# The short tile third of five in both layers, and layer 1's MLP pieces cast into the ring

### What is the reference?

```python
def _trunk(h, segs, states, p):                      # DEPTH = 2, D_MODEL = 1024, D_FF = 4096
    for layer in range(DEPTH):
        j = layer // 2
        if layer % 2 == 0:
            mixed, (a1, a2, a3, a4) = _even_mixer(h, segs, (ssd[j], ssd_conv[j], rg[j], rg_conv[j]), p, j)
        else:
            mixed, (a5, a6) = _odd_mixer(h, segs, (gla[j], hgrn[j]), p, j, layer)
        h = _layer_norm(ALPHA * h + mixed, p['ln1_g'][layer], p['ln1_b'][layer])
        h = _layer_norm(ALPHA * h + _sq_relu_mlp(h, p['mlp_w1'][layer], p['mlp_w2'][layer]),
                        p['ln2_g'][layer], p['ln2_b'][layer])
...
    h_p = jnp.concatenate([meta, x_prompt], axis=1)              # (8, 16 + 2048, 1024)
    h_p, (...) = _trunk(h_p, (N_META, x_prompt.shape[1]), _zero_states(...), p)
    y_prompt = h_p[:, N_META:]
    y_sample, (...) = _trunk(x_sample, (x_sample.shape[1],), (state_ssd, ..., state_hgrn), p)
```

### Which lines change?

The tile of 144 tokens becomes the third of each layer (passes 2 and 7). It now holds prompt tokens 1024 to 1039 of the 2064 and the samples; all sums stay the same. The prompt's states must therefore be carried out of it into the tiles behind, and the final prompt states leave from passes 4 and 9 (`cp`, `fo`). The small and the large passes lay their mixer buffers out differently in the same rooms: a pass of the other kind waits, at `fresh`, for the end of the mixer before it. That was so ahead of passes 4, 5 and 9 and is now so ahead of passes 2, 3, 5, 7 and 8. The 32 MLP pieces of layer 1 are no longer cast from DRAM to DRAM in layer 0 and read back in pass 5: pass 5 casts them straight into the ring and stores them (`df`, `sf`), as pass 0 does with its own. The lists of all engines are new.

```diff
-WIDTH = [512, 512, 512, 512, 144] * 2
+WIDTH = [512, 512, 144, 512, 512] * 2
-LASTS = (4, 9)
+SMALL_SSD, SMALL_GLA = 2, 7
+LASTS = (SMALL_SSD, SMALL_GLA)
...
+def same_rooms(p):
+
+    return 0 < p < 5 and p not in LASTS and p - 1 not in LASTS
...
-STORED_F = [q for q in range(F_PIECES)]
+STORED_F = [p * F_PIECES + q for p in (0, 5) for q in range(F_PIECES)]
...
-    if kind in ("dm", "df", "sm", "sf"):
+    if kind in ("dm", "sm"):
         return [0]
-    if kind in ("wm", "wf"):
+    if kind in ("df", "sf"):
+        return [0, 5]
+    if kind == "wf":
+        return [1, 2, 3, 4, 6, 7, 8, 9]
+    if kind == "wm":
         return [1, 2, 3, 4, 5, 6, 7, 8, 9]
...
     if kind == "wc":
-        return i < C_PIECES + F_PIECES
+        return i < C_PIECES
...
         def fresh(w, p):
...
-            elif p == 4:
+            elif p in (SMALL_SSD, SMALL_SSD + 1, 5):
                 for nm in ("t1", "y0", "y1"):
-                    w.wait_ge(*at("pool_rg2", 3, 3, nm))
...
+                    w.wait_ge(*at("pool_rg2", p - 1, 3, nm))
+                w.wait_ge(*at("dve_rg2", p - 1, 3, "c0"))
+                w.wait_ge(*at("dve_rg2", p - 1, 3, "c1"))
+                w.wait_ge(*at("dve_s2", p - 1, 7, "c"))
+                if p == SMALL_SSD + 1:
+                    w.wait_ge(*at("dve_sv", SMALL_SSD, 7, "d"))
+                    for s, v in state_done(SMALL_SSD, 8):
+                        w.wait_ge(s, v)
+                    w.wait_ge(sem["fins"], 32)
...
+            elif p in (SMALL_GLA, SMALL_GLA + 1):
+                w.wait_ge(*at("dve_c5", p - 1, 11, "y"))
+                w.wait_ge(*at("dve_c3", p - 1, 11, "s"))
+                if p == SMALL_GLA + 1:
+                    w.wait_ge(*at("dve_su", SMALL_GLA, 15, "d"))
+                    for s, v in state_done(SMALL_GLA, 16):
+                        w.wait_ge(s, v)
...
-                        w.wait_ge(*(stored_f(i) if p < 5 else cast_done(C_PIECES + i)))
+                        w.wait_ge(*stored_f(i if p < 5 else 5 * F_PIECES + i))
...
                 elif kind == "df":
-                    g, piece = p * F_PIECES + i, FIRST["b"] + i
+                    g, piece = p * F_PIECES + i, FIRST["b" if p < 5 else "d"] + i
...
-                    elif 0 < p < 4:
+                    elif same_rooms(p):
```

More of the change, by code:

```diff
@@ L215 @@
[L215 to L218, removed]
@@ new lines @@
+c0b.1.v1 c2.1.k c3.0.u0 c3.0.u c0a.2.q c0b.1.v0 c0b.0.g1 c0b.1.g1 c0b.0.g0 c0b.1.g0 c3.1.u0 c3.1.u c2.1.s c4.0.o0 c4.0.o c0a.2.k c0b.2.v1 c5.0
+c0b.2.v0 c0a.3.q c0b.3.v1 c0b.3.v0 p1.0 p1.1 p1.2 c4.1.o0 c4.1.o p1.3 c5.1 p1.4 p1.5 c2.2.s p1.6 c2.2.k p1.7 p1.8 p1.9 c0a.3.k c3.2.u0 p1.10 c3.2.u
+p1.11 p1.12 c0a.4.k p1.13 c0b.2.g0 c2.3.k p1.14 c2.3.s p1.15 c3.3.u0 c3.3.u c0b.2.g1 c4.2.o0 c4.2.o p2.0 c5.2 p2.1 c0b.3.g0 c2.4.k p2.2 c0b.4.v0
+c0b.3.g1 c4.3.o0 c4.3.o c3.4 c0a.4.q c0a.5.k c5.3 p2.3 c0b.5.v0 c0b.4.g0 p2.4 c0a.5.q c2.4.s c0a.6.k c2.5.k c4.4 c0b.5.g0 c2.5.s c5.4 c0a.6.q c3.5
@@ new lines @@
+c5.10 su.14.c c3.10 lsf.7.x su.14.d c3.11 c4.11 su.15.a su.15.b c5.11 su.15.c su.15.d lr.0 op.0 op.1 op.2 op.3 op.4 lsm.0 lsm.1.s lsm.1.x lsm.3.x
+lsm.2 lsm.3.s lsm.4 c0a.0.gk c0a.1.gk c0a.2.gk op.5 op.6 op.7 lsm.5.s c0a.3.gk lsm.6 lsm.5.x c0a.0.k lsm.7.s lsm.7.x c0b.0.v0 c0b.0.g1 c0a.1.k
+c0b.0.g0 c2.0.k c0a.0.q c0a.1.q c0b.0.v1 c0b.1.v0 c0b.1.v1 c2.1.k c0b.1.g0 c3.0.u0 c3.0.u c0b.1.g1 p1.0 p1.1 c0a.2.q p1.2 p1.3 p1.4 p1.5 p1.6 p1.7
+c2.0.s c0a.2.k c2.1.s c4.0.o0 c4.0.o c0b.2.v1 p1.8 p1.9 p1.10 p1.11 c5.0 p1.12 p1.13 c0a.3.k c0b.2.g0 c0b.2.v0 c0b.2.g1 c3.1.u0 c3.1.u c0b.3.v1
@@ new lines @@
+c0b.3.v0 p1.14 p1.15 c2.2.s c2.2.k c0a.3.q c3.2.u0 c3.2.u c2.3.k c4.1.o0 c4.1.o c0b.3.g1 c5.1 c2.3.s c0b.3.g0 c0a.4.q c0a.4.k p2.0 p2.1 c0b.4.v0
+c3.3.u0 c3.3.u p2.2 c4.2.o0 c4.2.o c0a.5.k c0a.5.q c5.2 c2.4.k c2.4.s p2.3 c0a.6.k p2.4 c0b.5.v0 p2.5 c4.3.o0 c4.3.o c3.4 c0b.4.g0 c5.3 c0a.6.q
+c0b.6.v0 c2.5.s c0b.5.g0 c2.5.k p1.16 p1.17 p1.18 p1.19 c4.4 c3.5 p2.6 c5.4 p2.7 c0a.7.k p1.20 p1.21 c0a.7.q c2.6.k c2.6.s p1.22 p1.23 p1.24 c3.6
+p1.25 c4.5 p1.26 c0b.7.v0 p1.27 c5.5 p1.28 c0b.6.g0 p1.29 p1.30 c0a.8.k p1.31 c0a.8.q c2.7.k c2.7.s c0b.7.g0 c0a.9.k c3.7 c0a.9.q c4.6 c0b.8.g0
@@ new lines @@
+lsf.3.s p2.15 lsf.4 lsf.5.s op.0 lsf.6 lsf.7.x lsf.7.s op.1 op.2 op.3 op.4 op.5 lsm.1.x op.6 op.7 lsm.3.x lsm.0 lsm.1.s lsm.5.x lsm.2 lsm.3.s lsm.7.x
+lsm.4 lsm.5.s lsm.6 lsm.7.s p1.0 p1.1 p1.2 p1.3 p1.4 p1.5 p1.6 p1.7 p1.8 p1.9 p1.10 p1.11 p1.12 p1.13 p1.14 p1.15 p2.0 p2.1 p2.2 p2.3 p2.4 p2.5 p2.6
+p1.16 p1.17 p1.18 p2.7 p1.19 p1.20 p1.21 p1.22 p1.23 p1.24 p1.25 p1.26 p1.27 p1.28 p1.29 p1.30 p1.31 p2.8 p2.9 lsf.0 p2.10 lsf.1.x lsf.1.s p2.11 lsf.2
+p2.12 lsf.3.x lsf.3.s p2.13 p2.14 p2.15 lsf.4 lsf.5.x lsf.5.s lsf.6 lsf.7.s lsf.7.x
@@ new lines @@
+z.6 s2.5.b0 s1.6.d0 s1.6.d1 s2.5.b s2.6.eb s2.6.b0 gn.1.q0 sl.10 cv.12 s1.7.d0 s1.7.d1 gn.1.q1 s2.7.eb sl.11 cv.13 z.7 rg1.0.e0 s2.6.b s2.7.b0
+rg1.0.e1 s2.7.b rg1.1.e0 gn.1.q2 cv.14 rg1.0.r0 rg1.0.i0 rg1.0.q0 rg1.1.e1 cv.15 rg1.0.i1 rg1.0.r1 gn.1.q rg1.0.q1 rg1.0.l0 gn.1.x cv.16 cv.17
+rg1.0.w0 rg1.0.l1 rg1.1.r0 rg1.1.r1 rg1.1.i1 cv.18 rg1.1.i0 rg1.1.q1 rg1.1.q0 cv.19 rg1.0.w rg1.2.i0 rg1.1.l1 rg1.1.l0 rg1.1.w rg1.1.w0 rg1.2.e1
+rg1.2.r0 rg1.2.i1 rg1.2.r1 rg1.2.e0 rg1.2.q0 rg1.2.q1 rg1.3.r1 rg1.3.i1 rg1.3.r0 rg1.3.e1 rg1.3.i0 rg1.2.l0 rg1.3.q1 rg1.2.l1 rg1.2.w0 rg1.2.w
@@ new lines @@
+rg1.1.e0 cv.14 gn.1.q rg1.1.e1 rg1.0.r0 gn.1.x rg1.0.q0 p1.18 p1.19.r p1.20 p1.19.s rg1.0.i1 p1.21.r cv.15 p1.21.s rg1.0.r1 rg1.0.l0 rg1.0.q1 cv.16
+rg1.0.i0 rg1.1.r0 cv.17 rg1.1.i0 rg1.1.r1 rg1.1.i1 p1.22 p1.23.r p1.24 rg1.1.q1 p1.25.r p1.23.s rg1.0.l1 p1.26 rg1.0.w rg1.1.l1 rg1.1.q0 rg1.1.w
+rg1.0.w0 p1.27.r p1.25.s cv.18 cv.19 p1.28 p1.27.s rg1.2.e1 p1.29.r p1.30 p1.29.s rg1.1.l0 p1.31.r rg1.1.w0 p1.31.s rg1.3.e1 rg1.2.r1 rg1.2.i1
+rg1.2.r0 rg1.2.i0 rg1.2.e0 rg1.2.q1 rg1.2.q0 lsf.0 rg1.3.r0 lsf.1 rg1.2.l1 rg1.3.q0 rg1.2.w lsf.2 rg1.2.l0 rg1.3.e0 rg1.3.r1 rg1.3.i1 rg1.3.q1
@@ L623, in passes_of @@
     if kind in ("bm", "sv", "ci", "co"):
+        return [SMALL_SSD]
+    if kind == "cp":
         return [4]
-    if kind in ("su", "fo"):
+    if kind == "fo":
         return [9]
+    if kind == "su":
+        return [SMALL_GLA]
     if kind in ("sx", "si", "so"):
-        return [4, 9]
+        return [SMALL_SSD, SMALL_GLA]
     if kind in ("dt", "dt2", "cv", "sl", "z", "bt", "cb", "s1", "s2", "s3", "gn", "rg1", "rg2"):
@@ L772, in build @@
     ssd_s = dout("ssd_s", [8, 128, 2048])
-    tail_o = dout("tail_o", [128, 1020])
-    rg_o = dout("rg_o", [128, 136])
+    tail_s = dout("tail_s", [128, 960])
+    tail_p = dout("tail_p", [128, 60])
+    rg_s = dout("rg_s", [128, 128])
+    rg_p = dout("rg_p", [128, 8])
     gla_p = dout("gla_p", [128, 1024])
@@ L786, in build @@
         sem = {key: ctx.enter_context(nc.semaphore(key)) for key in sorted(total)}
-        for nm in (["hbx", "h0", "h1", "consts", "wdt", "cb", "wax", "small1", "cst", "fin"] + ["wm%d" % j for j in range(RM)] + ["wf%d" % j for j in range(RF)]
+        for nm in (["hbx", "h0", "h1", "consts", "wdt", "cb", "wax", "small1", "cst", "fins", "fin"] + ["wm%d" % j for j in range(RM)] + ["wf%d" % j for j in range(RF)]
                    + ["xm%d" % j for j in range(RM)] + ["xf%d" % j for j in range(RF)] + ["sm%d" % j for j in range(RM)] + ["sf%d" % j for j in range(RF)] + ["wc%d" % j for j in range(NCAST)] + ["hs%d" % j for j in range(5)] + ["ys0", "ys1"]
@@ L1102, in back @@
                 return p, i - k
-            return (p - 1, 12 + i - k) if p > 5 else None
+            return (p - 1, 12 + i - k) if p > 5 and p not in LASTS and p - 1 not in LASTS else None
         def sp_program(e):
@@ L1138, in sp_program @@
                         w.wait_ge(sem["hs%d" % (p - 2)], 16)
+                        if p == SMALL_SSD + 2:
+                            for s, v in state_done(SMALL_SSD, 8):
+                                w.wait_ge(s, v)
                     else:
                         w.wait_ge(sem["ys%d" % (p % 2)], 16 * ((p - 7) // 2 + 1))
+                        if p == SMALL_GLA + 2:
+                            for s, v in state_done(SMALL_GLA, 16):
+                                w.wait_ge(s, v)
                     if p >= 5:
                         w.wait_ge(sem["hs%d" % (p - 5)], 16)
-                    if p == 6:
-                        for s, v in state_done(4, 8):
-                            w.wait_ge(s, v)
                     e.dma_start(out=h32[p % 2][:, 0:8 * WIDTH[p]], in_=hin_of(p)).then_inc(sem["h%d" % (p % 2)], 16)
@@ L1161, in sp_program @@
                     elif i == 0:
-                        w.wait_ge(*((sem["hs2"], 16) if p == 4 else (sem["ys1"], 32)))
-                    e.dma_start(out=V["Sn"][i % 2][:, :], in_=st_ssd[i] if p == 4 else st_gh[i]).then_inc(sem["si%d" % (i % 2)], 16)
+                        w.wait_ge(*((sem["hs%d" % (SMALL_SSD - 2)], 16) if p == SMALL_SSD else (sem["ys1"], 16)))
```

(58 more changed lines are left out.)

781 lines of the change are left out of this document (374 added, 407 removed), and 29 rows, old and new, of the table BANKS.

### What did one profiled run look like?

How to read it: one execution, slowest core, us unless ns; L and a number is a source line. 1 busy time by engine, 2 the same in 40 slices (tenths; PEclk the granted TensorE clock), 3 DMA queues, 4 the chain that set the end, 5 groups by cost and what they waited for, 6 DMA issues and landing times.

```text
span 2599.9 us, 51201 instructions; the slowest of 8 cores (2570.8 to 2600.1 us)
## 1 busy us (share of the span) xinstructions
PE 2321.9 (89%) x14844; PEld 1233.3 (47%) x14844; DVE 1814.8 (70%) x3323; ACT 1602.7 (62%) x2913; POOL 807.2 (31%) x1010
## 2 busy tenths in 40 slices
PE   5757898999888999799999999999999999979976
PEld 2423443444334544345566555545554555445555
DVE  5986997687668777976697556666567666666562
ACT  3474665454866476437699567657586686566652
POOL 2363245222443244443222102120122011165540
PEclk8878999999999999699999999999999999989988
DMA  8766699999899999888647743444444534588987
GB/s 163 184 144 179 137 192 188 199 214 180 174 240 169 212 196 228 243 243 270 190 153 244 250 140 138 140 144 163 143 152 136 191 140 128 162 280 287 303 274 236
DMA packets 123421, 503.78 MB, mean 194 GB/s; under 512 B 13824, under 2 KB 14352, under 8 KB 113936
## 3 DMA queue, kind: packets, MB, share of 16 engines
q1 hardware_dynamic: 101808, 420.04, 50.4%
q0 software_dynamic: 21344, 80.48, 21.7%
HBM read 505.24 MB, written 111.35 MB: 237 GB/s over the span
## 4 chain that ended last, share of the span: by engine, by line
PE 53%; DVE 16%; DMA 13%; issue 9%; ACT 5%; POOL 3%; DVEq 1%; SPq 0%; ACTq 0%; POOLq 0%
PE bank L1199 53%; DMA wf_s<-wbf 6%; DVE xc L1970 4%; DVE h L1970 2%; DMA wm_s<-wbf 1%; DMA hbx_s<-hin 1%; DVE xc L1967 1%; ACT L1544 1%; DMA gh_s<-Sng 1%; DVE h L1962 1%; DMA hbx_s<-hsp 1%; DVE Sx L1970 1%; DMA wm_s<-wts 1%; DMA Sng<-st_gh 1%; DVEq L715 1%
## 5 line engine op out<-in xcount | busy, mean ns | idle before, releaser
L1199 PE MATMUL bank<-hbx_s,wm_s 128*128 128x512 bf16 (+1 forms) x3040 | 625.7, 355 | 38.3 <-DMA wm_s<-wts 24.7
L1199 PE MATMUL bank<-hbm_s,wf_s 128*128 128x512 bf16 (+1 forms) x2560 | 519.8, 357 | 41.7 <-DMA wf_s<-wbf 18.6
L1199 PE MATMUL bank<-hid_s,wf_s 128*128 128x512 bf16 (+1 forms) x2560 | 502.8, 352 | 17.9 <-DMA wf_s<-wbf 11.4
L1199 PEld LDWEIGHTS bank<-hbx_s,wm_s 128*128 128x128 bf16 x3040 | 280.0, 100 | 315.3 <-issue 62.0
L1544 ACT ACT_TABLE_LOAD x266 | 341.3, 1283 | 68.8 <-PE bank L1199 33.3
L1199 PEld LDWEIGHTS bank<-hbm_s,wf_s 128*128 128x128 bf16 x2560 | 235.7, 101 | 277.7 <-issue 65.7
L1199 PEld LDWEIGHTS bank<-hid_s,wf_s 128*128 128x128 bf16 x2560 | 232.3, 99 | 257.0 <-issue 35.6
L1199 PE MATMUL bank<-yT_s,wm_s 128*128 128x512 bf16 (+1 forms) x1280 | 253.5, 358 | 29.4 <-POOL yT_s L2383 23.8
L1546 ACT ACTIVATE rl<-bank 128x512 f32<-128x512 f32 (+1 forms) x320 | 165.8, 533 | 180.9 <-PE bank L1199 168.9
L1962 DVE TENSOR_TENSOR hid_s<-bank,rl 128x512 bf16<-128x512 f32 (+1 forms) x256 | 147.4, 591 | 143.0 <-ACT rl L1546 139.8
L1970 DVE SCALAR_TENSOR_TENSOR xc<-u,pcol_s,xc 128x512 f32<-128x512 f32 (+2 forms) x288 | 190.5, 661 | 31.6 <-DVE xc L1970 1.4
(11 more groups left out here) (270 smaller groups left out, 4025.7 us busy)
## 6 DMA issues: line engine op xcount, KB each, us to landing
wf_s<-wbf SPq DMA_DIRECT2D x288, 512.0 KB, 6.2
wm_s<-wbf SPq DMA_DIRECT2D x284, 512.0 KB, 6.2
wbf<-wts POOLq DMA_DIRECT2D x68, 512.0 KB, 16.2
wf_s<-wts POOLq DMA_DIRECT2D x32, 512.0 KB, 11.8
wbf<-wf_s SPq DMA_DIRECT2D x32, 512.0 KB, 11.5
wm_s<-wts POOLq DMA_DIRECT2D x26, 512.0 KB, 10.3
wbf<-wm_s SPq DMA_DIRECT2D x26, 512.0 KB, 9.2
h<-hin SPq DMA_DIRECT2D x4, 2048.0 KB, 12.3
```

The costliest lines, as they stand in the source:

```text
L1199: return e.matmul(out, lhsT=lhsT, rhs=rhs, start=start, stop=stop)
```

### What were the times without the change?

| | |
|---|---|
| time, median of 3 | 2607.87 us (2605.39 to 2615.45) |
| the profiled execution: spans of the 8 cores | 2570.8 to 2600.1 us |
| mean granted TensorE clock of the 8 cores | 0.953 to 0.961 of full |
| PE / DVE / ACT / POOL busy, slowest core | 89% / 70% / 62% / 31% |
| chain that ended last | PE 53%, DVE 16%, DMA 13%, issue 9%, ACT 5% |
| DMA | 503.78 MB, mean 194 GB/s |

### Faster or slower?

Slower: a run takes 1.1% more time than it did.

The changed kernel took 2638.07 us in the median of 4 runs (2635.11 to 2641.45), the kernel before 2606.63 us (2604.76 to 2615.45) on the same chip: ratio 1.0113, 95% interval 1.0088 to 1.0138. It is slower by 1.1%, about 30 us. The profiled execution took 2635.11 us; its slowest core spanned 2633.6 us, and all cores lie between 2617.5 and 2633.6 us at a mean granted clock of 0.939 to 0.944 (before 0.953 to 0.961).

A forecast was written before the change was run, and what follows sets the result against it. TensorE was taken to bound most of the kernel, short of work in layer 0 and at the end. The terms -24 - 20 + 8 + 8 = -28 us gave 2580 us, range 2540 to 2630.

The forecast's parts named there:

- a drain of 4: Both layers: two more changes of mixer buffer layout drain the mixer, costing 4 us each.
- The gain at the end: Last MLP: with a full tile last, TensorE's idle time falls from 38 to 14 us, gaining 24 us.
- the strongest rival: Short tile starves TensorE in layer 0, drains delay the mixer: 30 us more, only 10 from the end, about 2630 us.
- The casts: Layer 0: moving 32 DRAM-to-DRAM casts, 143 us of transfer time, to pass 5 removes 20 us of TensorE idle time.
- The short tile in layer 0: Layer 0: the short tile with its states meets the remaining casts, costing an estimated 8 us.

### Why was the prediction wrong?

The forecast was 2580 us, 28 us faster. The kernel became about 30 us slower, out of the range and on the other side. What was moved is the short tile of 144 tokens, with its 16 sample states, from the end of both layers to their middle, and the 32 weight casts.

**The main cause of the slowdown lies in layer 1, behind the mixer of pass 6: there the short tile, moved to the middle, leaves TensorE idle for 94.5 us instead of 70.8.** Up to there the kernels are within 4 us of each other. From there on the kernel before takes 853.3 us and the changed one 881.4, 28 us more, of which 24 are idle time. The forecast for these passes was 20 us less (-24 and a drain of 4). With the short tile moved in layer 1 alone, these passes took 880.9 us and the kernel was slower by 1.4%. The sum of this part, from the stages' times:

| Stages of layer 1 | before | after | difference |
|---|---|---|---|
| short mixer beside a full MLP | 235.3 | 265.5 | +30.2 |
| two full stages before; one after | 544.5 | 259.2 | |
| full mixer beside the short MLP, after only | | 203.9 | |
| last MLP alone: short before, full after | 73.5 | 152.8 | |
| the last three rows together | 618.0 | 615.9 | -2.1 |

The first row holds 13 more matmuls than it did, so a little of its 30 us is work that was taken out of the rows below.

**The gain at the end (forecast -24) was the step that failed first.** It was the largest term. It said that 38 us of idle time at the end would shrink to 14, as the full MLP would hide its weight transfers. It did hide them: 15.1 us of waits for weights went away. But the same rows show 33.3 us of idle time in the last MLP after, and 33.0 before. The 512-wide layer norms stand before and behind it with no other work beside them: 15.5 us instead of 8.0 until its first matmul, 22.9 instead of 10.9 behind its last. I allowed 10 us more for the wider layer norm and took the rest of the MLP's idle time as 4; the two together made 14 where 33 was measured. A short tile at the end has poor matmuls but also a short tail, and the two cancel here.

**What the short mixer costs in the middle of layer 1 was not in the sum, beyond a drain of 4; TensorE's idle time in that stage rose by 21 us.** The sum looked only for starving in layer 0, and the strongest rival did too. Put in the middle, that mixer must be woven with the head of the next, and its engines' orders changed. With the old order in that stage the stage took 241.5 us instead of 265.5; 14 of these 24 us came back in the next stage, whose head then ran later. All the passes behind the mixer of pass 6 then took 872.1 us instead of 881.4, and the kernel as a whole was slower than before by 0.6% instead of 1.1%. By the passes' times the new order carries about a third of the 28 us.

How it does so is seen in the trace, and not tried link by link. 15 of the 21 us are lost where the MLP's matmuls are used up and the mixer is not yet done: that stretch is now 46.3 us long with TensorE idle for 20.9, and was 24.4 long with 5.5 idle. In it the last of the 16 states is stored 1998 us into the run, 1.6 us behind a store of 2 MB of outputs. The first step of the next mixer waits for that store (7.3 us of TensorE), and the mixer's last weights are issued behind both stores and take 12.2 us to land instead of 3.6. Of the other idle time there, most is short waits for ScalarE and VectorE. ScalarE had 16.6 us more to do in the stage, about 10 of them loads of its function tables (38 instead of 30, at 1.28 us); with the old order there were 30 again.

The waits cost more than their length. In that last stretch the granted clock has a mean of 0.71, a mixture of the 2.4 GHz and the 1.2 GHz level, where it was 0.86; over the stage it is 0.90 instead of 0.94. TensorE is busy for 218.6 us instead of 209.7 there, in part for the added matmuls, and for 4 us more over all the passes behind the mixer of pass 6. The Trainium skill, "TensorE: Matmul & The Clock Gate", section "HAM oscillation — how this bites in real kernels", tells that gaps between groups of matmuls let the clock gate fall back, so that the next group starts slow. The trace agrees: the stretch with 20.9 of 46.3 us idle has the granted clock of 0.71, and the one with 5.5 of 24.4 us idle has 0.86.

**The casts (forecast -20) were sized nearly right where they left; nothing was booked where they went, and that cost hangs on the order.** With the casts alone, layer 0 ended 17 us earlier. By the end of the mixer of pass 6 the whole 17 us and 3 more were given back, and that kernel was slower than before by 0.4%. 12 of these 20 us are a single wait of TensorE for mixer weights: they were issued behind stores of freshly cast pieces and landed 17.2 us later, with the DMA engines 99% busy around them. The stage of the mixer of pass 6 took 8 us more, 279.6 us at a DMA share of 0.75. In the changed kernel the same casts cost nothing there: the stages of the mixers of passes 5 and 6 took 267.5 and 263.0 us with them, and 267.4 and 264.4 with the casts put back into layer 0. Putting them back, in the places that I gave them, made the kernel about 70 us slower, so the new way of casting does not explain the changed kernel's loss. The Trainium skill, "Perfetto Trace Analysis", section "Optimization Strategy", says that interleaving stretches with different contended engines may improve a kernel. The runs agree only in part: the casts alone relieved layer 0 by 17 us, and the kernel's time did not fall.

**The short tile in layer 0 (forecast +8, with a drain of 4) was sized about right, as far as the runs show.** With the casts direct in both, the mixer of pass 5 ended 12 us later with the tile moved in layer 0 alone (1482.1 us) than with the old tiles (1470.2). The rival of the forecast, a short tile that starves TensorE beside the mixer's casts, has its signs there too: 47.5 us idle in the short mixer's stage instead of 25.3, at a granted clock of 0.89 instead of 0.91. It did not come to the 30 us that this rival gave it. All in all, layer 0 and the mixers of passes 5 and 6 came out 4 us slower, where the casts, the tile and its drain were to make them 8 us faster (-20 + 8 + 4).

**The drains (forecast +4 each) were named rightly and do not act alone.** One wait of 7.3 us was to be seen in layer 1. With a second buffer that wait was gone, a wait of 6.2 us for weights stood in its place, and the stage took 267.4 us against 265.5. That of layer 0 was not tried.

What stays open: of the 28 us, the old order gives back 9. Of the other 19, 6 are then in the short mixer's stage and 13 in the three behind it. They may belong to the place as such, a short MLP beside a full mixer in the middle and a full MLP beside nothing at the end, or to an order that is still not good; no run here tells these apart. The stages of the short tile in layer 0 were not reordered at all. In the two kernels that moved one layer only, the joint of old and new lists cost about 10 us, so their totals hold that cost too; the conclusion on layer 1 rests on the stages behind the joint, not on the total. Each stage time is that of one core in one execution.

### What carries over to other kernels?

Cut both traces where the same work ends, not at the same clock time, before any cause is believed, and compare the counts of matmuls in the pieces: here one subtraction put 28 of 32 us into the last passes of layer 1, and one run with half of the change confirmed it. A piece that leaves an engine idle may be cheapest at the end, as here, where nothing follows that its drain and its stores can hold up; moving it away trades its own idle time for that of the piece which then stands last. And price transfers twice, where they leave and where they go: the same casts gave 20 us back in one order and nothing in another, and the average DMA share of 42% could not tell which.

### What did the runs show of the hardware that was not expected?

The same 32 casts of 512 KB had very different prices. Taken out of the old layer 0 they gave 17 us; put into the new one, beside the short tile's states, they cost about 70 us. The DMA share there rose from 0.71 and 0.77 to 0.90 and 0.95, and TensorE also became slower in granted clock (0.92 and 0.85 instead of 0.98 and 0.89). The two differ in tiles and in order as well, so they do not give a price for the share alone; they show that one price for a cast does not carry from one order to another.

How long a DRAM-to-DRAM cast of 512 KB takes to land followed neither their number nor the DMA share. On core 2 the median was 17.1 us for the 68 casts of the kernel before and 8.4 us for the 36 that the changed kernel keeps. But it was 11.9 us for 68 casts when they were put back into the changed kernel, beside a DMA share of up to 0.95, and 13.2 us for 36 in the old order of tiles.

A wait on a chain of transfers can have two faces. In the changed kernel a compute step waited for a state store, and a weight load was issued behind it and took 12.2 us to land instead of 3.6; with only the compute step freed, a wait of 7.3 us became one of 6.2 us elsewhere.
